# A core's own columns of x, summed from masked ranges instead of loaded a second time

## What was changed

Only the 256 columns of each tile of x are loaded (`xw` becomes `x_all`), so x covers two slots of raw_x and not three. Four flags of 1 or 0, one for each group, come with `norm1`. VectorE multiplies the window of group 1 by its flag, adds the windows of groups 2 and 3 times theirs, and the 64 columns of group 0 (which has zeros before it), into `x_window` in area_d, each operation waiting for the one before; u_own is computed from it. ScalarE takes x_own from x_window and waits for own_scaled first.

```diff
+X_IN_SLOTS = 2
-WINDOWS = ([[(-LEAD, ALWAYS)]] * PIECES + [[(U_DONE, ALWAYS)]] * 3 + [[(-LEAD, ALWAYS)]] * (X_SLOTS - 3 + B_SLOTS)
+WINDOWS = ([[(-LEAD, ALWAYS)]] * PIECES + [[(U_DONE, ALWAYS)]] * X_IN_SLOTS + [[(-LEAD, ALWAYS)]] * (X_SLOTS - X_IN_SLOTS + B_SLOTS)
...
-        n1 = sb("n1", [P, KD])
+        n1_in = sb("n1", [P, KD + GROUPS_T])
+        n1, is_group = n1_in[:, 0:KD], n1_in[:, KD:KD + GROUPS_T]
-        x_in = raw_x[:, 0:KD * XW].rearrange("p (t c) -> p t c", t=KD)
+        x_in = raw_x[:, 0:KD * S].rearrange("p (t c) -> p t c", t=KD)
+        x_window = area_d[:, 0:KD * W].rearrange("p (t c) -> p t c", t=KD)
-                sp.dma_start(x_in[:, CHUNK * n:CHUNK * n + CHUNK, :], xw[n]).then_inc(x_landed[n], 16)
+                sp.dma_start(x_in[:, CHUNK * n:CHUNK * n + CHUNK, :], x_all[n]).then_inc(x_landed[n], 16)
-                if PIECES <= slot < PIECES + 3 and before is None:
+                if PIECES <= slot < PIECES + X_IN_SLOTS and before is None:
                     sp.wait_ge(u_lo, KD)
                     sp.wait_ge(own_scaled, 1)
                     sp.wait_ge(x_squared, KD)
                     sp.wait_ge(own_kept, 1)
                     sp.wait_ge(g_projected, 1)
...
                 if s == OWN_AT + 1:
-                    act.activation(x_own, x_in[:, :, S + HALO:XW], ACT.Copy).then_inc(own_kept, 1)
+                    act.wait_ge(own_scaled, 1)
+                    act.activation(x_own, x_window[:, :, HALO:W], ACT.Copy).then_inc(own_kept, 1)
...
                 if s == OWN_AT:
                     dve.wait_ge(x_landed[IN_CH - 1], 16)
-                    dve.tensor_tensor(u_own[:, :, :], x_in[:, :, S:XW], n1[:, :].unsqueeze(2).broadcast_to([P, KD, W]),
-                                      ALU.mult).then_inc(own_scaled, 1)
+                    settle(dve.tensor_scalar(x_window, x_in[:, :, T - HALO:2 * T], is_group[:, 1:2], None, ALU.mult))
+                    for g in range(2, GROUPS_T):
+                        settle(dve.scalar_tensor_tensor(out=x_window, in0=x_in[:, :, T * g - HALO:T * g + T],
+                                                        scalar=is_group[:, g:g + 1], in1=x_window, op0=ALU.mult, op1=ALU.add))
+                    settle(dve.scalar_tensor_tensor(out=x_window[:, :, HALO:W], in0=x_in[:, :, 0:T], scalar=is_group[:, 0:1],
+                                                    in1=x_window[:, :, HALO:W], op0=ALU.mult, op1=ALU.add))
+                    dve.tensor_tensor(u_own[:, :, :], x_window, n1.unsqueeze(2).broadcast_to([P, KD, W]), ALU.mult
+                                      ).then_inc(own_scaled, 1)
                 if s == IN_CH - 2:
                     dve.wait_ge(fixed_landed, 32)
                     dve.wait_ge(padded, 3)
-                    dve.tensor_tensor(wg_scaled, wg_raw, n1[:, :].unsqueeze(2).broadcast_to([P, KD, 8]), ALU.mult).then_inc(wg_ready, 1)
+                    dve.tensor_tensor(wg_scaled, wg_raw, n1.unsqueeze(2).broadcast_to([P, KD, 8]), ALU.mult).then_inc(wg_ready, 1)
```

More of the change, by code:

```diff
@@ L204, in mix_place, with build @@
     return 4 * (head // 2) + 2 * k + head % 2
-def build(nc, xw, norm1, params, consts, weights, out):
+def build(nc, x_all, norm1, params, consts, weights, out):
     with ExitStack() as ctx:
@@ L478, in wait_slot @@
                     sp.wait_ge(aq_copied, 2)
-            sp.dma_start(n1[:, :], norm1).then_inc(n1_landed, 16)
+            sp.dma_start(n1_in[:, :], norm1).then_inc(n1_landed, 16)
             for p in range(N_PIECES):
@@ L488, in _ @@
                         cols = slice(COLS * k, COLS * k + COLS)
-                        sp.dma_start(x_in[:, k:k + 1, :], xw[0, :, k:k + 1, :]).then_inc(x_landed[0] if k else x0_landed, 16)
+                        sp.dma_start(x_in[:, k:k + 1, :], x_all[0, :, k:k + 1, :]).then_inc(x_landed[0] if k else x0_landed, 16)
                         sp.dma_start(slot[:, cols], tile_of(k, 1)).then_inc(tile_landed[k], 16)
@@ L1558 @@
                                  k_tiles(w_gates).reshape(P, -1)], axis=1)
+        x_all = np.ascontiguousarray(k_tiles(x_half.T).reshape(P, IN_CH, CHUNK, S).transpose(1, 0, 2, 3))
         norm1 = np.ascontiguousarray(tiles(own_first(half, norm1_w[0], 0)))
-        by_half.append((x_half, norm1, np.ascontiguousarray(params), stream(half, w_in[0], w_out[0], w_gate[0], w_up[0], w_down[0])))
+        by_half.append((x_all, norm1, np.ascontiguousarray(params), stream(half, w_in[0], w_out[0], w_gate[0], w_up[0], w_down[0])))
     in_maps = []
@@ L1563 @@
         group, half = core // HALVES, core % HALVES
-        x_half, norm1, params, weights = by_half[half]
-        window = np.concatenate([np.zeros((HALO, D), np.float32), x_half])[T * group:T * group + W]
+        x_all, norm1, params, weights = by_half[half]
         in_maps.append({
-            "xw": np.ascontiguousarray(np.concatenate([k_tiles(x_half.T), k_tiles(window.T)], axis=2)
-                                       .reshape(P, IN_CH, CHUNK, XW).transpose(1, 0, 2, 3)),
-            "norm1": norm1,
+            "x_all": x_all,
+            "norm1": np.concatenate([norm1, np.tile(np.arange(GROUPS_T) == group, (P, 1))], axis=1).astype(np.float32),
             "params": params,
```

## The program it belongs to

```python
def reference(x, norm1_w, w_in, ...):
    h = x                                           # (1, 256, 2048) float32
    u = rms_norm(h, norm1_w[l])
    proj = jnp.matmul(u, w_in[l])                   # 2048 -> 6152 columns
    mq, mk, mv, mo, mi, mf, aq, ak, av = split(proj)
    qk = silu(causal_short_conv(concat([mq, mk]), conv_w[l], conv_b[l]))   # 4 taps
    hm = rms_norm(mlstm_chunkwise(...)) * sigmoid(mo)                      # 4 heads
    ha = rms_norm(dilated window attention of qa, ka, va)                  # 8 heads
    h = h + jnp.matmul(concat([hm, ha]), w_out[l])
    u2 = rms_norm(h, norm2_w[l])
    h = h + jnp.matmul(silu(u2 @ w_gate) * (u2 @ w_up), w_down[l])         # D_FF 5632
```

## The kernel as it stood

| | before |
|---|---|
| median of 2 runs | 582.65 us (581.64 to 583.66) |
| the profiled execution's own time | 582.31 us |
| its span, slowest core (core 2) | 580.3 us; cores 577.5 to 580.3 us |
| PE / PEld busy | 477.2 us (82%) / 267.6 us (46%) |
| DVE / ACT / POOL busy | 113.4 / 102.7 / 26.8 us |
| DMA | 186.70 MB, mean 322 GB/s |
| x loads | 7 of 324 KB and 2 of 162 KB |

### Its profile

One profiled execution on the slowest core, in us unless ns is written; L12 is line 12 of the kernel. 1 busy time (PEld: TensorE's weight loads), 2 busy tenths in 40 slices (PEclk: granted clock), 3 DMA queues, 4 the chain that ended last, 5 costly groups with the idle time before them and its releaser, 6 DMA issues.

```text
span 580.3 us, 7173 instructions; the slowest of 8 cores (577.5 to 580.3 us)
## 1 busy us (share of the span) xinstructions
PE 477.2 (82%) x3096; PEld 267.6 (46%) x3096; DVE 113.4 (20%) x230; ACT 102.7 (18%) x188; POOL 26.8 (5%) x34
## 2 busy tenths in 40 slices
PE   4899889999999999999999866666666676666665
PEld 4889577778877785844533221221221121212121
DVE  3844444354543300021000000000000000000001
ACT  4731533244232211211100000000000000000000
POOL 0460000100010000002000000000000000000000
PEclk9999878888888889999999999999999999999999
DMA  8999999799559999999999999999999999999995
GB/s 226 329 333 341 335 336 343 281 305 343 189 148 323 337 343 346 344 346 325 328 348 344 343 345 330 336 343 348 345 344 334 338 343 347 344 345 337 336 341 176
DMA packets 27694, 186.70 MB, mean 322 GB/s; under 512 B 3216, under 2 KB 3856, under 8 KB 5648
## 3 DMA queue, kind: packets, MB, share of 16 engines
q1 hardware_dynamic: 27584, 186.19, 94.7%
q10 hardware_dynamic: 80, 0.07, 0.0%
HBM read 185.98 MB, written 0.26 MB: 321 GB/s over the span
## 4 chain that ended last, share of the span: by engine, by line
DMA 53%; PE 43%; SPq 1%; DVE 1%; issue 1%; ACT 0%; DVEq 0%
DMA raw_x<-weights 17%; DMA raw_late<-weights 11%; PE bank L790 11%; DMA area_a<-weights 11%; DMA raw<-weights 9%; PE bank L771 6%; PE bank L772 5%; PE bank L773 5%; DMA raw_own<-weights 5%; PE bank L805 3%; PE bank L855 3%; PE bank L815 3%; PE bank L1069 1%; PE bank L929 1%; DVE w_lo L1195 1%; PE bank L864 1%
## 5 line engine op out<-in xcount | busy, mean ns | idle before, releaser
L790 PE MATMUL bank<-raw_late,area_c 128*64 128x512 f32 x304 | 72.8, 601 | 28.4 <-DMA raw_late<-weights 28.4
L790 PE MATMUL bank<-raw_x,area_c 128*64 128x512 f32 x232 | 55.7, 601 | 20.8 <-DMA raw_x<-weights 20.8
L1483 DVE COPY area_e<-bank 128x512 f32<-128x512 f32 x11 | 7.6, 692 | 260.9 <-PE bank L790 260.9
L790 PEld LDWEIGHTS bank<-raw_late,area_c 128*64 128x64 f32 x304 | 20.4, 136 | 78.1 <-issue 41.1
L790 PE MATMUL bank<-raw,area_c 128*64 128x512 f32 x168 | 41.2, 601 | 17.9 <-DMA raw<-weights 17.9
L753 ACT ACTIVATE area_e<-bank 128x512 f32<-128x512 f32 x11 | 6.6, 597 | 243.4 <-PE bank L790 243.4
L790 PEld LDWEIGHTS bank<-raw_x,area_c 128*64 128x64 f32 x232 | 15.2, 136 | 54.9 <-DMA raw_x<-weights 27.5
L790 PE MATMUL bank<-area_a,area_c 128*64 128x512 f32 x96 | 24.3, 599 | 10.3 <-DMA area_a<-weights 10.3
L771 PE MATMUL bank<-w_hi,u_store 128*128 128x512 f32 x64 | 29.4, 459 | 2.7 <-DVE w_lo L1195 2.7
L790 PEld LDWEIGHTS bank<-raw,area_c 128*64 128x64 f32 x168 | 10.8, 136 | 43.5 <-issue 27.4
L773 PE MATMUL bank<-w_hi,u_store 128*128 128x512 f32 x64 | 28.3, 442 | 0.0
(11 more groups left out here) (250 smaller groups left out, 642.2 us busy)
## 6 DMA issues: line engine op xcount, KB each, us to landing
raw_x<-weights SPq DMA_DIRECT2D x50, 1024.0 KB, 28.5
raw_late<-weights SPq DMA_DIRECT2D x45, 1024.0 KB, 32.7
raw<-weights SPq DMA_DIRECT2D x43, 1024.0 KB, 26.0
area_a<-weights SPq DMA_DIRECT2D x16, 1024.0 KB, 32.3
raw_b<-weights SPq DMA_DIRECT2D x10, 1024.0 KB, 25.0
raw_own<-weights SPq DMA_DIRECT2D x7, 1024.0 KB, 32.5
raw_x<-xw SPq DMA_DIRECT2D x7, 324.0 KB, 11.6
area_c<-weights SPq DMA_DIRECT2D x1, 1024.0 KB, 16.2
```

What stands on the lines that cost most here:

```text
L790: mm = pe.matmul(ps[T * k:T * k + T, :], tile(k), w[:, k, :], start=start and T * k >= added, stop=stop, skip_group_check=added > 0)
L1483: dve.tensor_copy(up_sb, bank[ffn_bank(g, 1)][:, :]).then_inc(up_copied, 1)
```

## A guess before measuring

DMA was taken to bound the load of x and first weights, then TensorE. 1.65 us of saved transfer, VectorE's delay nearly absorbed, start AK 0.5 to 1.65 us sooner; about 1.2 us reaches the end: 581.4 us (578.5 to 584.5).

## Timing with the edit

Run time went up by 0.6%.

| | before | changed |
|---|---|---|
| median | 583.09 us (20 runs, 581.02 to 586.90) | 586.70 us (21 runs, 583.31 to 598.46) |
| ratio | | 1.006, 95% interval 1.0031 to 1.0088 |
| profiled execution's own time, span | 582.31 us, 580.3 us | 593.55 us, 591.5 us |
| DMA bytes | 186.70 MB | 186.14 MB |

The change makes the kernel slower by 3.6 us (0.6%). A granted clock of 1.00 is 2.4 GHz for TensorE, 0.50 is 1.2 GHz.

What follows compares the result with a forecast made beforehand.

Steps and rivals of the forecast that it cites:

- The saved 544 KB: Load of x: 544 of 2592 KB less ahead of the AK weights, about 1.65 us of transfer at 338 GB/s.
- VectorE's chain: Three wide multiply-adds, a wide multiply and waits ahead of the gate weights' scaling: 5 us, gate matmuls about 3 us later.
- TensorE's slack ahead of AK: 2.71 us idle at 71.6 us plus some 1 us of stretched MO matmuls nearly absorb the delay; AK 0.5 to 1.65 us sooner.
- The slot freed from the start: A raw_x slot free from the start gains nothing: the queue never ran dry here, and later slots are the same.
- The way to the other side: VectorE's chain takes 8 us, as ScalarE waits before its last squares and delays the sum; slack overrun, about 585 us.

## Afterwards

### Why the prediction was wrong

Forecast was 581.4 us (578.5 to 584.5), 1.2 us faster; measured was 586.7 us, slower by 3.6 us, ratio 1.006 (1.0031 to 1.0088).

**The main cause.** The change puts four operations of VectorE, which sum the core's own columns of x, ahead of its scaling of the gate weights. TensorE idles about 4 us for those (3.78 us in front of the gate matmuls on core 2, none before), and there its clock falls from 2.4 to 1.2 GHz, in the idle time or within a microsecond of its end. In three traced executions of the changed kernel this happened on all 24 cores, behind waits of 3.8 to 4.3 us, and on none of the 16 cores of the two traced executions of the kernel before, which has no such wait there (two of those cores did fall later, at 45 to 46 us in the middle of MQ, the block behind the gate matmuls, and had been at 0.81 since 23 us). AK, the first block of attention matmuls, starts at 75.7 to 76.9 us instead of 72.9 to 74.3 on the cores that get the clock back within 7 us, 2.9 us later by the means, near the 3.6 us of the median.

That this delay is handed on to the end is read from one trace of each kernel, not shown by a run: by the means those cores are 3.5 us later at the first output matmuls (223.2 for 219.8 us), 3.0 us later at the first feed-forward matmuls (273.0 to 275.3 us, before 269.8 to 274.4 us) and 2.1 us longer in their spans. On the cores that keep 0.50 for 41 us AK starts at 92 us and the core spans 588.9 to 591.5 us for 579.1 to 583.0. In five of the seven executions over 590 us the longest core has the same mean clock as these (0.911 to 0.915); the two longest executions have 0.925 and 0.928 there and were not traced, so their cause is open.

With the window loaded instead of summed, and the rest of the change kept, the time was that of the kernel before (ratio 1.0007, 0.9964 to 1.005), on a chip on which the changed kernel itself was not run; two variants that keep the sum, one with the gate weights scaled first and one with TensorE kept busy, took 588.5 to 592.0 us there, where the fastest executions of the kernel before took 578.9 and 579.5 us.

The Trainium skill, "TensorE: Matmul & The Clock Gate", section "Part 1: The HAM clock gate", under "What's actually happening", says that an idle array is throttled to 1.2 GHz and that activity releases the throttle. The traces agree on the fall (32 gate matmuls took 3.21 us behind a wait, 1.93 us without one). On the release they agree for 13 of 24 cores; on the other 11 TensorE stayed at 1.2 GHz for 41 us, and in the 15 us read of that stretch it was busy for all 15.

Point by point:

- *The saved 544 KB end the transfers ahead of AK 1.65 us sooner.* Right, nearly: VectorE took up its last split of the block before at 29.61 instead of 30.75 us, and ScalarE its first split of AK's weights at 70.32 instead of 71.85 us, 1.53 us sooner. But it did not start AK sooner, since AK no longer waits for weights: the wait of 2.71 us is gone from the trace.
- *VectorE's chain costs 5 us and delays the gate matmuls by 3.* Near: 5.75 us (31.30 to 37.05), as the multiply-adds took up to 1.7 us and not 1.3; and 38.60 for 35.68 us, 2.92 us later.
- *The delay is nearly absorbed by TensorE's slack ahead of AK.* This is the step that failed, in three terms. First, the pace of TensorE behind the wait was taken as before; at half the clock another 1.3 us were lost on core 2 up to the next block, MQ (it starts at 41.74 for 37.55 us, 4.19 us later), and on the cores that stayed low AK came 15 us behind the others. Second, the 1 us by which 48 matmuls of MO, the block ahead of AK, were stretched was no slack but the clock: the granted clock had gone to 0.81 at 61.5 us, and 16 of these matmuls take 2.33 us at 0.81 and 1.95 us at 1.00. From the start of MO to that of AK it took 17.35 us before, without the wait, and 17.27 us after. Third, the 2.71 us were core 2's, the most of the eight; the others idled 0.9 to 2.1 us there, and the time is that of the slowest core. On core 2 the true sum is 4.19 - 2.71 - 0.08 = 1.40 us, as the trace has it (75.71 for 74.31); on core 6, with 1.26 us of slack, AK came 3.66 us later.
- *The slot freed from the start is worth nothing.* Right as far as shown: the run with two slots and the window loaded had the time of the kernel before.
- *The way to the other side: a chain of 8 us, and ScalarE late with its squares.* The time named, 585 us, was near 586.7, but by luck, as the way was another. The chain took 5.75 us and not 8; ScalarE did wait 8.5 us for the window, yet no wait of TensorE for the squares' sum appears.

What stays open: on the two chips of the experiments where both kernels were run they gave other ratios. The changed kernel took 590.4 us where the kernel before took 601.0 (0.9804, 0.9769 to 0.9839), and 592.4 us where that took 599.3 (0.9925, 0.975 to 1.01). A trace of the kernel before at 600.6 us shows two cores at 0.81 from 23 us and at 0.50 from 45 us on; why the changed kernel was spared that wasn't tried. With 32 matmuls of no use put in front of the wait, so that TensorE works through it, the clock held and AK started 1.7 us earlier than on the cores with the short fall, but the time stayed the same (590.5 for 590.4 us); in the traced execution half of the cores went to 0.81 at 73 us.

The idle time itself may cost nothing at the end. On one chip the cores that kept a mean clock of 0.98 or more span 572.5 us in the changed kernel (14 cores) and 575.1 us in the kernel before (30 cores), so there the change gains 2.6 us; its cores at 0.95 to 0.98, with the long fall, span 584.4 us. One gain that the traces show lies at the wait for AK's weights: in the kernel before the clock falls to 0.50 beside it, at 73 to 75 us, on seven of 16 traced cores, for 3.4 to 6.8 us, and in the changed kernel, which has no such wait, on none of 24. How much of the 2.6 us is this and how much the 544 KB was not tried.

### What to carry to other kernels

Before work is put on an engine off the critical path, look whom it makes wait, in program order, and not only for the value that it computes: here a small scaling behind it held up TensorE. A wait of some microseconds on TensorE is not priced by its length; read the granted clock of the stretch behind it. Compare cores of like clock before you call a kernel faster or slower. Take the slack from the core that has least of it, and try to show that a step is slack before spending it: here a stretch that looked like waiting was a lower clock.

### What the runs showed of the hardware that was not expected

- The low clock can outlast its cause by far. One program, one wait of 2.52 us on cores 0 and 6: core 6 kept 1.00, core 0 ran at 0.50 for 31 us. Behind waits of 3.8 to 4.3 us the changed kernel was back at 1.00 within 7 us on 13 of 24 cores and stayed low for 41 us on 11. In the low stretch TensorE is never idle (15.00 us busy of 15). A core with the long fall spans 12 to 14 us more than one that keeps 0.98 or more (medians 584.4 and 572.5 us on one chip, 583.3 and 570.1 on another, 577.8 and 563.9 in the first comparison; all of the changed kernel).
- The clock has a third level: 0.81, from about 61 us on all cores of the first trace of the kernel before, from 73 us on four of eight cores of the kernel kept busy, for 160 us. In the kernel kept busy the first output matmuls came at 200 us without it and at 220 us with it. The Trainium skill, "TensorE: Matmul & The Clock Gate", section "Seeing it yourself", tells of a peak-current limit that takes the whole die to 13/16 once a third core on it runs dense matmuls. The level agrees (0.81); but in one traced execution of the kernel before it came at 23 us on cores 6 and 7 alone, while cores 4 and 5 of that die kept 1.00 until 70 us, so the trace does not bear out the whole die.
- A granted clock of 0.81 does not protect from 0.50: on cores 6 and 7 of that execution it fell from one to the other at 45 to 46 us, in the middle of MQ, with TensorE 100% busy (9.00 us of 9, then 15.00 of 15).
- The TENSOR_SCALAR over 1088 columns took 1.25 us on all cores of six traces, and 0.77 us on all eight of the seventh, where the gate weights were scaled first; why is not known. The multiply-adds took 1.3 to 1.7 us each.
